# A hybrid diffusion layer on eight cores: projections in named pairs of PSUM banks, two of them in the gates' pairs

**Trace summary.** One profiled execution on the slowest core, in us unless ns is written; L12 is line 12 of the kernel. 1 busy time (PEld: TensorE's weight loads), 2 busy tenths in 40 slices (PEclk: granted clock), 3 DMA queues, 4 the chain that ended last, 5 costly groups with the idle time before them and its releaser, 6 DMA issues.

```text
span 754.6 us, 9536 instructions; the slowest of 8 cores (744.5 to 754.6 us)
## 1 busy us (share of the span) xinstructions
PE 631.0 (84%) x3100; PEld 281.6 (37%) x3100; DVE 470.5 (62%) x550; ACT 409.8 (54%) x505; POOL 144.4 (19%) x178
## 2 busy tenths in 40 slices
PE   0458659968759979999977989999699999999993
PEld 0122224436314324444433434446244444344441
DVE  1257977687994547959979769920233256789313
ACT  1547785679752558756595684223122267766212
POOL 2001001010100100221133300211001026975300
PEclk9997886867657869999999999999889999999997
DMA  8997517391693515793333344899517765999932
GB/s 188 226 245 164 87 29 112 57 144 25 142 217 143 88 24 85 112 155 68 57 56 56 56 70 77 187 164 167 91 16 115 122 99 92 205 189 171 169 54 111
DMA packets 23190, 87.45 MB, mean 116 GB/s; under 512 B 2789, under 2 KB 3045, under 8 KB 22120
## 3 DMA queue, kind: packets, MB, share of 16 engines
q0 software_dynamic: 18720, 63.58, 52.8%
q1 hardware_dynamic: 4424, 23.27, 9.7%
HBM read 144.11 MB, written 6.30 MB: 199 GB/s over the span
## 4 chain that ended last, share of the span: by engine, by line
PE 51%; DVE 19%; ACT 12%; issue 10%; DMA 6%; DVEq 0%; SPq 0%; POOL 0%; ACTq 0%; POOLq 0%
PE psum_all L746 11%; PE psum_all L795 10%; PE psum_all L891 5%; PE psum_all L543 5%; PE psum_all L678 3%; PE psum_all L877 3%; DVE ft_p L1654 3%; DVE ft L1593 3%; DMA sb_wring<-win 3%; PE psum_all L733 2%; DMA x<-xs 2%; PE psum_all L508 2%; DVE ft_p L1657 2%; PE psum_all L854 2%; PE psum_all L531 2%
## 5 line engine op out<-in xcount | busy, mean ns | idle before, releaser
L746 PE MATMUL psum_all<-h,sb_wring 128*128 128x512 bf16 x768 | 176.5, 387 | 15.4 <-DVE ft L1596 9.8
L746 PEld LDWEIGHTS psum_all<-h,sb_wring 128*128 128x128 bf16 x768 | 75.3, 99 | 113.5 <-issue 32.6
L1593 DVE SCALAR_TENSOR_TENSOR ft<-psum_all,sb_pp,ft 128x1008 f32<-128x1008 f32 x48 | 60.5, 1261 | 29.3 <-ACT ft L1210 29.2
L1210 ACT ACTIVATE ft<-psum_all,sb_pp 128x1024 f32<-128x1024 f32 x48 | 57.3, 1199 | 35.1 <-PE psum_all L746 34.8
L1596 DVE SCALAR_TENSOR_TENSOR ft<-psum_all,sb_pp,ft 128x1008 f32<-128x1008 f32 x48 | 60.8, 1267 | 5.0
L795 PE MATMUL psum_all<-hid,sb_wring 128*128 128x512 bf16 x264 | 59.5, 382 | 0.8 <-DVE hid L1583 0.8
L459 PE MATMUL psum_all<-sb_csil,sb_wring 128*128 128x2 bf16 x384 | 11.8, 164 | 41.0 <-DMA sb_wring<-wada 20.4
L1654 DVE SCALAR_TENSOR_TENSOR ft_p<-psum_all,sb_pp,ft_p 128x510 f32<-128x510 f32 x48 | 35.7, 743 | 16.2 <-ACT ft_p L1271 16.2
L354 POOL DMA_DIRECT2D sb_wring<-wup x36 | 20.0, 558 | 129.7 <-PE psum_all L678 55.8
L877 PE MATMUL psum_all<-h_p,sb_wring 128*128 128x512 bf16 x192 | 42.6, 379 | 1.4 <-DVE ft_p L1657 1.4
L877 PE MATMUL psum_all<-h_p,wring 128*128 128x512 bf16 x192 | 42.2, 379 | 1.6 <-DVE ft_p L1657 1.6
(11 more groups left out here) (191 smaller groups left out, 1074.0 us busy)
## 6 DMA issues: line engine op xcount, KB each, us to landing
sb_wring<-wup POOLq DMA_DIRECT2D x36, 512.0 KB, 7.7
sb_wring<-wada POOLq DMA_DIRECT2D x24, 512.0 KB, 13.7
x<-xs SPq DMA_DIRECT2D x4, 2048.0 KB, 17.5
sb_wring<-wdn POOLq DMA_DIRECT2D x20, 384.0 KB, 13.0
sb_wring<-win POOLq DMA_DIRECT2D x13, 512.0 KB, 6.9
wring<-wup POOLq DMA_DIRECT2D x12, 512.0 KB, 10.0
wring<-wdn POOLq DMA_DIRECT2D x12, 384.0 KB, 15.4
xres<-xs SPq DMA_DIRECT2D x4, 1024.0 KB, 18.0
```

The costliest lines, as they stand in the source:

```text
L746: ins = pe.matmul(ps[:, b + t, :], lhsT=wcol(s, k, h), rhs=h2[:, k, cols(t)], start=k == 0, stop=k == 7)
L1210: act.activation(out=ft[:, o, h, :], in_=wide(b), func=AF.Identity, bias=pp[:, pcols("fb", fc)], scale=pp[:, pcols("fw", 48 + fc)]).then_i ...
L1593: dve.scalar_tensor_tensor(out=sv[:, :, 1:64], in0=pv[:, :, 0:63], scalar=pp[:, pcols("fw", fc)], in1=sv[:, :, 1:64], op0=ALU.mult, op1=AL ...
```

**Starting point.**

| | us |
|---|---|
| median of 3 runs | 753.23 (751.57 to 753.35) |
| the profiled execution: its time | 756.21 |
| span of its slowest core (all: 744.5 to 754.6) | 754.6 |
| PE busy | 631.0 (84%) |
| DVE busy | 470.5 (62%) |
| ACT busy | 409.8 (54%) |
| POOL busy | 144.4 (19%) |

**Task.**

```python
def rglru_direction(xc, h0, w_a, b_a, w_x, b_x, lam, reverse):
    r = sigmoid(blockdiag(xc, w_a) + b_a);  i = sigmoid(blockdiag(xc, w_x) + b_x)
    log_a = -LRU_C * r * softplus(-lam)
    a = exp(log_a);  b = sqrt(-expm1(2 * log_a)) * (i * xc)
    return scan(h[t] = a[t] * h[t-1] + b[t])          # from h0, either direction

def mixer(h, ...):
    xr, yr, u, v = split(h @ w_in, 4)                 # 512 channels each
    xc = dw_conv(xr, width 4)
    o_lru = gelu(yr) * (hf + hb)                      # both directions
    s = sgu_ws @ chunks(gelu(v)) + sgu_bs             # 4 groups
    o_sgu = gelu(u) * s
    return concat(rms_norm(o_lru), rms_norm(o_sgu)) @ w_out

def layer(x, mod, ...):                               # mod = silu(c) @ w_ada + b_ada, six parts
    x = x + g1 * mixer(rms_norm(x) * (1 + sc1) + sh1)
    x = x + g2 * conv_ffn(rms_norm(x) * (1 + sc2) + sh2)
```

**Change tried.** The turn of two pairs gives way to a table of pairs: y0 goes to the gates' r pair (G), y1, u1 and v2 to their i pair (H), the rest to A and B. The modulation products go to bank 4, between the gates of two blocks. The order of the products on TensorE, of the reads on ScalarE and of the modulation adds on VectorE changes with it, and so do the order of the weights in the ring and the counts by which GpSimd loads ahead. ScalarE takes out the last xr product (xr3) in two parts, after the tanh pairs of units (1, 0) and (1, 1), and no longer ahead of y0. No product, activation or multiply is added or removed.

```diff
-MODBANK = {1: 2, 2: 2, 3: 0}
+MODG = 4
+A, B, G, H = 0, 2, 4, 6
+PBANK = {("xr", 2, "hi"): A, ("xr", 2, "lo"): B, ("xr", 3, "hi"): A, ("xr", 3, "lo"): B, ("y", 0): G, ("y", 1): H, ("y", 2): A,
+         ("y", 3): B, ("u", 0): A, ("u", 1): H, ("u", 2): B, ("u", 3): A, ("v", 2): H, ("v", 3): B, ("v", 0): A, ("v", 1): B}
...
-    wseq = [wada_d[u] for u in range(8)] + [win_d[0], win_d[1]] + [wada_d[u] for u in range(8, 12)]
-    wseq += [win_d[2], win_d[3], win_d[4]] + [wada_d[u] for u in range(12, 16)] + [win_d[5], win_d[6], win_d[7]]
+    wseq = [wada_d[u] for u in range(8)] + [win_d[0], win_d[1], win_d[2], win_d[3]] + [wada_d[u] for u in range(8, 12)]
+    wseq += [win_d[4], win_d[5]] + [wada_d[u] for u in range(12, 16)] + [win_d[6], win_d[7]]
...
         def mods(i):
-            b = rot()
-            bank(b, (v_mod, (i, 1)))
+            bank(MODG, (v_mod, (i, 1)))
             for u in range(*MODS[i]):
-                mod(u, b)
+                mod(u, MODG)
...
         xr2(3, 1)
         xr2(3, 0)
-        mods(1)
-        gate(1, 0)
         proj("y", p_y, 0)
         proj("y", p_y, 1)
+        gate(1, 0)
         gate(1, 1)
         proj("y", p_y, 2)
         gate(1, 2)
         proj("y", p_y, 3)
+        mods(1)
         proj("u", p_u, 0)
-        mods(2)
+        proj("u", p_u, 1)
         gate(2, 0)
-        proj("u", p_u, 1)
         proj("u", p_u, 2)
         gate(2, 1)
+        gate(2, 2)
         proj("u", p_u, 3)
-        gate(2, 2)
+        mods(2)
         vproj(2)
-        mods(3)
         gate(3, 0)
         vproj(3)
+        gate(3, 1)
         vproj(0)
-        gate(3, 1)
+        gate(3, 2)
         vproj(1)
-        gate(3, 2)
+        mods(3)
...
         exps(0)
         sqrts(0)
+        y(0)
+        y(1)
+        tanh(1, 0, "r")
+        tanh(1, 0, "i")
...
-        xr_hi(3, rot())
-        xr_lo(3)
-        rot()
-        y(0)
-        tanh(1, 0, "r")
-        tanh(1, 0, "i")
-        y(1)
+        xr_hi(3, PBANK["xr", 3, "hi"])
         tanh(1, 1, "r")
         tanh(1, 1, "i")
-        y(2)
+        xr_lo(3)
         tanh(1, 2, "r")
         tanh(1, 2, "i")
+        y(2)
+        exps(1)
+        sqrts(1)
         y(3)
         uu(0)
-        rot()
-        exps(1)
-        sqrts(1)
         uu(1)
         tanh(2, 0, "r")
         tanh(2, 0, "i")
         uu(2)
         tanh(2, 1, "r")
         tanh(2, 1, "i")
-        uu(3)
         tanh(2, 2, "r")
         tanh(2, 2, "i")
-        v(2)
-        rot()
         exps(2)
         sqrts(2)
-        v(3)
+        uu(3)
+        v(2)
         tanh(3, 0, "r")
         tanh(3, 0, "i")
-        v(0)
+        v(3)
         tanh(3, 1, "r")
         tanh(3, 1, "i")
-        v(1)
+        v(0)
         tanh(3, 2, "r")
         tanh(3, 2, "i")
+        v(1)
         exps(3)
...
-        mod(1, MODBANK[1])
         for c in range(4):
...
             if c < 2:
-                mod(c + 2, MODBANK[c + 2])
+                mod(c + 1, MODG)
             if c == 2:
                 sgu(3)
+                mod(3, MODG)
```

More of the change, by code:

```diff
@@ L43 @@
 W = 1024
-SGU0 = 0
-MODBANK = {1: 2, 2: 2, 3: 0}
+MODG = 4
+A, B, G, H = 0, 2, 4, 6
+PBANK = {("xr", 2, "hi"): A, ("xr", 2, "lo"): B, ("xr", 3, "hi"): A, ("xr", 3, "lo"): B, ("y", 0): G, ("y", 1): H, ("y", 2): A,
+         ("y", 3): B, ("u", 0): A, ("u", 1): H, ("u", 2): B, ("u", 3): A, ("v", 2): H, ("v", 3): B, ("v", 0): A, ("v", 1): B}
 SQDVE = 2
@@ L368, in pool_program @@
         load(5)
-        use(1)
+        use(3)
         for u in range(4):
             use(1)
-        use(3, 4)
+        use(2, 5)
         for u in range(4):
             use(1)
-        use(3, 4)
+        use(2, 4)
         for u in range(4):
@@ L488, in xr_h @@
             ins.then_inc(*p_xr.up((0, "h")))
[L490 to L495, removed]
         held = {}
@@ L513, in xr2 @@
         def xr2(m, half):
-            b = rot()
+            b = PBANK["xr", m, "hi" if half else "lo"]
             xr(m, 2 * half + 1, b + 1)
@@ L538, in proj @@
             li, s = held[name]
-            b = rot()
+            b = PBANK[name, m]
             bank2(b, (a_gelu, (name, m)))
@@ L550, in vproj @@
                 held["v"] = (take(), take())
-            b = rot()
+            b = PBANK["v", q]
             bank2(b, (a_gelu, ("v", q)))
@@ L565, in sgu @@
         def sgu(g):
-            b = rot()
+            b = A if g % 2 == 0 else B
             bank2(b, (v_os, g))
@@ L627, in tensor_program @@
         xr(1, 0, 0)
-        nslot[0] = 1
         xr2(2, 1)
@@ L911, in rstd @@
             act.activation(out=out if to is None else to, in_=out, func=AF.Exp, scale=-0.5).then_inc(*a_rstd.up(key))
[L913 to L917, removed]
         def evac(m, key, src, srcs):
@@ L941, in xr_lo @@
         def xr_lo(m):
-            b = rot()
             act.wait_ge(*p_xr.at((m, 0)))
             act.wait_ge(*p_xr.at((m, 1)))
-            evac(m, 1, slice(0, W), wide(b))
+            evac(m, 1, slice(0, W), wide(PBANK["xr", m, "lo"]))
         def tanh(c, u, kind):
@@ L976, in gelu @@
         def gelu(name, sg, m, dst):
-            b = rot()
             act.wait_ge(*sg.at(m))
-            act.activation(out=dst, in_=wide(b), func=AF.Gelu_apprx_tanh).then_inc(*a_gelu.up((name, m)))
+            act.activation(out=dst, in_=wide(PBANK[name, m]), func=AF.Gelu_apprx_tanh).then_inc(*a_gelu.up((name, m)))
         def sq_s():
@@ L1037, in scalar_program @@
         xr_one(1, 0, 0)
-        nslot[0] = 1
         act.wait_ge(*v_conv.at((0, "lo", "far")))
-        xr_hi(2, rot())
+        xr_hi(2, PBANK["xr", 2, "hi"])
         tanh(0, 1, "r")
@@ L1365, in sgu @@
             dve.wait_ge(*a_gelu.at(("u", g)))
-            b = 2 * ((g + SGU0) % 2)
+            b = A if g % 2 == 0 else B
             dve.tensor_tensor(out=gu[:, g, :], in0=wide(b), in1=gu[:, g, :], op=ALU.mult).then_inc(*v_os.up(g))
```

**Forecast.** Between 105 and 224 us no engine was taken as full; the order in which engines block each other, including the four projection PSUM banks, bounds the kernel. Sum: 753.2 - 13 + 6 = 746.2 us; predicted 746, range 739 to 752.

**After the run.** Run time stayed within half a per cent, down by 0.35%.

The changed kernel takes 749.87 us in the median of 12 runs, against 752.30 us for the kernel before in 12 runs beside it: a ratio of 0.9965, 95% interval 0.9948 to 0.9982.

A forecast was written before the change was run, and what follows sets the result against it.

The forecast's parts named there:

- VectorE's first scan multiply some 4 us sooner: First block: VectorE no longer waits behind the first modulation add, so its first multiply could start some 4 us before 116.60 us.
- the second block's exponentials start near 128 us and its square roots end near 140 us: ScalarE, second exponentials ahead of y3 and u0: table load near 128 instead of 143.43 us, square roots end near 140 instead of 155.63.
- VectorE follow 13 us sooner: VectorE, free near 140 us, follows ScalarE's second square roots some 13 us sooner; the sum subtracts 13 us.
- 3 us for a pause of TensorE and a slow restart before u2: Two gates wait for a gelu and a modulation add in their banks; TensorE pauses some 5 us before u2: 3 us lost.
- 3 us for the late v weight beyond what ScalarE's third set hides: The second v weight waits for u3's ring slot; its 6.30 us load costs 3 us beyond ScalarE's third exponentials and square roots.
- The way to the other side: V weight takes twice 6.30 us, all v products run slow: whole gain lost, about 757 us; chance of slower 0.12.

**Why the prediction was right in direction and wrong in size.**

**Main cause of the outcome.** The change brought the recurrent stage 13.0 us ahead (mean start of the third block's first multiply: 176.9 us before, 163.9 after) and lost 9.3 us of that in the last quarter of the stage: from the third block's first multiply to the fourth's it takes 34.6 us instead of 25.3. So 3.7 us were left at the fourth block, and the time fell by about 2.6 us, 0.9965 of before, where 746 us, about 7 us less, had been predicted. Of the 9.3 us, 5.9 went into two waits in a row for the v products. The second v weight waits for the ring slot that u3 releases, and TensorE stood idle 5.26 us for it; right behind it, the i gates of unit (3, 0) share a pair of banks with v2, which ScalarE reads only after the third block's square roots, and v3 stands behind those gates in TensorE's list. With the weight loaded early alone TensorE stood idle 5.10 us at those gates instead and the kernel took 746.75 us (0.9953 of before), with v3 ahead of those gates alone 748.58 us (0.9950), with both 742.74 us (0.9881, interval 0.9854 to 0.9908), and the quarter shrank from 34.6 to 28.7 us.

**The gain was read rightly, its first part less well than it looks.** The prediction had VectorE's first scan multiply some 4 us sooner, since the modulation add no longer stands in front of it: it came 4.3 us sooner. It had the second block's exponentials start near 128 us and its square roots end near 140 us: 128.62 and 140.82 us on the profiled core. But it set these against core 7 before, which ran late; in the mean over the cores both came 12.2 us sooner (140.7 to 128.5 and 152.9 to 140.7 us), not the 15.4 and 15.6 us of the forecast. It had VectorE follow 13 us sooner: 11.4 us at the second block, 13.0 us at the third. ScalarE also reads u3 and v2 behind the third square roots now and ahead of them before, about 0.9 us each, so an estimate of up to 1.8 us of that lead is work put off and not time won. Both parts of the gain are needed. With y0 and y1 put back into the xr banks, behind ScalarE's read of the last xr product, TensorE stood idle 9.52 us again and the kernel took 752.03 us (1.0014 of before). With the exponentials alone put back behind u0 it took 751.51 us (1.0009). Either one undone costs the whole gain.

**First step that failed: 3 us for a pause of TensorE and a slow restart before u2.** The pause is there (5.93 us on the profiled core, until ScalarE has read u1), but the kernel before had one of 5.86 us for the same reason, ScalarE inside the second block's exponentials and square roots, only ahead of other gates:

```profile
159.21 2.02 PE L531 MATMUL psum_all<-xcb,sb_gw 128*128 128x512 bf16 x4 [5.86 <-ACT ls L955]
```

It is no new cost: the second block, from its first multiply to that of the third, takes 24.3 us after (163.9 less 139.6) and 25.9 before. That term should have been nothing; the stretch even became 1.6 us shorter.

**Second step that failed: 3 us for the late v weight beyond what ScalarE's third set hides, and nothing else in the last block.** This was the term that carried the error: the last quarter gave back 9.3 us. The load itself took 5.92 us on the chain, close to the 6.30 us it was sized with, and it landed at 166.25 us, when ScalarE was just coming out of its third set (166.53 us). What that set did not hide is the v2 product behind the load, and TensorE's slow restart made it 2.6 us longer (6.25 us for a v product that takes 3.66). ScalarE waited 4.3 us for v2 in the mean, and then 2.38, 1.32 and 1.32 us for v3, v0 and v1 on every core; before, it waited 2.7 us there in all. An early load alone moved the fourth block by only 1.4 us (198.5 to 197.1 us). The step left out was the order behind the load. Before the change ScalarE read v2 ahead of the third exponentials, and TensorE did v3 and v0 during those exponentials and square roots (ScalarE, then TensorE, core 7 before; line 558 is v):

```profile
171.31 1.02 ACT L979 ACTIVATE gv<-psum_all 128x1024 bf16<-128x1024 f32 x1 [2.22 <-PE psum_all L558]
172.35 1.28 ACT L962 ACT_TABLE_LOAD   x1
...
181.72 1.28 ACT L979 ACT_TABLE_LOAD   x1
...
174.73 8.57 PE L558 MATMUL psum_all<-sb_wring,h_lo 128*128 128x256 bf16 x64
```

After it, v2 shares the gates' pair and is read behind the square roots, so the three v products after it wait too. The sum had no term for it. Of the two errors, 3 us too much before u2 and 6.3 us too little in the last quarter (9.3 less 3), 3.3 us remain: 3.7 us gained at the fourth block where 7 were predicted. That the forecast came as near as it did is in part luck: without the first error the sum would have been 743 us. The time gained about 2.6 us, and 3.7 lies within its interval (0.9948 is 3.9 us).

**The way to the other side did not come.** For a slower kernel the prediction named a v weight load of twice 6.30 us, with all v products slow behind it. The load kept its length, and only the first v product was slow.

**What is left open.** With both waits removed the last quarter still takes 28.7 us, 3.4 us more than before the change. VectorE, which waited for nothing there before, has one wait left in that run, 2.9 us in the mean, for the spatial-gating products, and a modulation add of about 0.3 us that stood ahead of this quarter before (VectorE, core 1):

```profile
186.55 1.22 DVE L1358 TENSOR_TENSOR gu<-psum_all,gu 128x1024 f32<-128x1024 f32 x1 [3.33 <-PE psum_all L579]
```

These products need v1. ScalarE begins to read v1 16.8 us after the third block's first multiply, where before it was 11.9 us (means): it now reads u3, v2 and the last tanh pair ahead of it in this quarter. The last modulation products, which now stand between v1 and the gating, can be only a small part: the gating products start 0.78 us after the end of ScalarE's read of v1, and 0.37 us before the change. That is read from the traces; no run tried another order of these reads.

**What to carry to other kernels.**

When work is moved forward, follow it up to the point where the stage ends, and look there for what used to be done in its shadow: here two products (v3 and v0) that once ran during ScalarE's exponentials and square roots now waited behind them. A bank shared by name is an order: whoever writes it next waits for its reader's place in another engine's list, and everything behind that writer waits too. And where two waits stand in a row, removing either shows almost nothing (0.1% each here, within the noise), removing both shows what they cost together (0.8%), so one failed experiment does not clear a suspect.

**What the runs showed of the hardware.**

A weight load of 512 KB for which TensorE stood idle took 5.92 us on the chain after, and another 6.30 us before. The Trainium skill's page "DMA: Bandwidth & Descriptors", section "Anatomy of one DMA — SWDGE (gpsimd) path", gives about 2.0 us and the bytes at 436 GB/s, by which an estimate would be 3.2 us. The trace differs, and the measurement decides; three more loads of the same size were issued right behind this one (160.85 us on), and the DMA engines were busy 0.99 of the window 161.4 to 166.6 us. No run here separates that sharing from the load itself.

TensorE's clock fell in these waits. The stretches of the changed kernel around the late weight, core 4 (length, busy us and instructions of each engine, granted clock, DMA share, GB/s):

```profile
161.40:166.60 5.20, 0.00 (x0) 0.00 (x1) 3.95 (x5) 5.16 (x6) 1.57 (x3) 0.86 0.99 135
166.60:170.00 3.40, 3.37 (x17) 2.35 (x18) 3.17 (x4) 0.95 (x1) 0.00 (x0) 0.50 0.99 142
...
174.70:187.00 12.30, 12.25 (x109) 10.26 (x109) 5.80 (x5) 7.42 (x8) 0.00 (x0) 1.00 0.39 64
```

After 5.26 us without a matmul the granted clock is 0.50, the lower level of 1.2 GHz, for the first half of the v2 product, and 1.00, 2.4 GHz, from the second v product on. The page "TensorE: Matmul & The Clock Gate" of the Trainium skill, section "Part 1: The HAM clock gate (the "warmup" mystery)", names these two levels, the lower for an idle and the higher for a busy array; the trace agrees. So a wait of 5.26 us here cost 2.6 us more in the product behind it, and with that weight loaded early the 5.10 us wait before the gates did the same: 1.91 us for the next 8 matmuls of a v product in place of 1.04.

A change of ScalarE's function table costs 1.28 us in these rows and nothing visible beside it: between the end of the y2 read at 128.60 us and the first exponential at 129.91 us lies only the load at 128.62 us (ScalarE, core 4 after):

```profile
127.57 1.03 ACT L964 ACTIVATE ol<-psum_all 128x1024 f32<-128x1024 f32 x1
128.62 1.28 ACT L948 ACT_TABLE_LOAD   x1
129.91 3.51 ACT L948 ACTIVATE ls<-ls,sb_lamh 128x1024 f32<-128x1024 f32 x3
```

The Trainium skill's page "ScalarE: Activation LUTs", section "What ACT_TABLE_LOAD costs", adds a drain of about 1.38 us to the 1.28; the trace agrees with the load and shows no such drain.
